# Splitting each weight unit in two separately signalled pieces, in a two-layer encoder step

**Profile.** How to read it: one execution, slowest core, us unless ns; L and a number is a source line. 1 busy time by engine, 2 the same in 40 slices (tenths; PEclk the granted TensorE clock), 3 DMA queues, 4 the chain that set the end, 5 groups by cost and what they waited for, 6 DMA issues and landing times.

```text
span 644.2 us, 10123 instructions; the slowest of 8 cores (643.0 to 644.9 us)
## 1 busy us (share of the span) xinstructions
PE 614.5 (95%) x2992; PEld 493.4 (77%) x2992; DVE 519.7 (81%) x474; ACT 473.7 (74%) x526; POOL 17.0 (3%) x36
## 2 busy tenths in 40 slices
PE   3989999989999999999999999999999999999995
PEld 2867888768787677888887788887878667788884
DVE  3669886888989478978888888887998848899884
ACT  5598767688868468867677987778777846977773
POOL 0000010000100000000000000000010000000000
PEclk9999999999999999999999999999999999999999
DMA  8999999999999988999999999999999997999960
GB/s 236 325 338 340 339 331 340 336 342 341 347 332 324 345 308 290 326 334 340 346 347 328 335 334 340 347 344 325 334 341 343 335 337 251 316 329 335 348 232 28
DMA packets 29987, 206.02 MB, mean 320 GB/s; under 512 B 3610, under 2 KB 3738, under 8 KB 5744
## 3 DMA queue, kind: packets, MB, share of 16 engines
q1 hardware_dynamic: 28176, 199.23, 91.5%
q0 software_dynamic: 1760, 6.14, 2.9%
HBM read 204.24 MB, written 1.12 MB: 319 GB/s over the span
## 4 chain that ended last, share of the span: by engine, by line
PE 73%; DMA 8%; ACT 7%; DVE 6%; issue 5%; ACTq 0%; SPq 0%; DVEq 0%
PE psum L871 23%; PE psum L882 22%; PE psum L874 22%; DMA raw<-in_weights 8%; PE psum L890 3%; DVE w_lo L711 2%; ACT w_hi L517 2%; DVE w_lo L706 2%; ACT w_hi L512 1%; PE psum L1054 1%; ACT gated L543 1%; ACT x_hi L567 1%; ACT L572 1%; PE psum L1038 1%; ACT gated L583 0%
## 5 line engine op out<-in xcount | busy, mean ns | idle before, releaser
L706 DVE TENSOR_TENSOR w_lo<-raw,w_hi 128x2048 fp32r<-128x2048 f32 x172 | 389.7, 2284 | 18.0 <-ACT w_hi L517 12.0
L517 ACT ACTIVATE w_hi<-raw 128x2048 fp32r<-128x2048 f32 x172 | 325.3, 1915 | 29.1 <-DMA raw<-in_weights 17.0
L871 PE MATMUL psum<-w_hi,x_hi 128*128 128x512 f32 x448 | 179.7, 401 | 0.8 <-ACT w_hi L517 0.8
L874 PE MATMUL psum<-w_hi,x_lo 128*128 128x512 f32 x448 | 175.0, 391 | 0.0
L882 PE MATMUL psum<-w_lo,x_hi 128*128 128x512 f32 x448 | 120.3, 390 | 0.8 <-DVE w_lo L706 0.8
L871 PEld LDWEIGHTS psum<-w_hi,x_hi 128*128 128x128 f32 x448 | 84.1, 188 | 19.9 <-issue 3.8
L882 PEld LDWEIGHTS psum<-w_lo,x_hi 128*128 128x128 f32 x448 | 84.0, 188 | 19.0 <-issue 1.2
L871 PE MATMUL psum<-w_hi,y_hi 128*128 128x512 f32 x240 | 95.1, 396 | 3.2 <-DVE y_lo L711 3.2
L874 PEld LDWEIGHTS psum<-w_hi,x_lo 128*128 128x128 f32 x448 | 84.3, 188 | 15.8
L874 PE MATMUL psum<-w_hi,y_lo 128*128 128x512 f32 x240 | 93.5, 390 | 0.0
L882 PE MATMUL psum<-w_lo,y_hi 128*128 128x512 f32 x240 | 74.0, 390 | 0.0
(11 more groups left out here) (101 smaller groups left out, 393.1 us busy)
## 6 DMA issues: line engine op xcount, KB each, us to landing
raw<-in_weights SPq DMA_DIRECT2D x187, 1024.0 KB, 14.9
cache_t<-in_cache_k_t POOLq DMA_DIRECT2D x2, 1024.0 KB, 11.7
first<-in_cache_v POOLq DMA_DIRECT2D x2, 1024.0 KB, 20.5
raw<-in_weights SPq DMA_DIRECT2D x2, 512.0 KB, 8.5
first<-in_first SPq DMA_DIRECT2D x1, 512.0 KB, 10.2
pool_w<-in_pool_w POOLq DMA_DIRECT2D x2, 256.0 KB, 7.9
x<-in_x SPq DMA_DIRECT2D x1, 448.0 KB, 16.3
cache_t<-in_final_norm POOLq DMA_DIRECT2D x1, 448.0 KB, 6.4
```

What stands on the lines that cost most here:

```text
L517: last = act.activation(w_hi[:, i % N_HI, :], raw[:, i % N_RAW, :], ACT.Copy)
L706: last = dve.tensor_tensor(w_lo[:, i % N_LO, :], raw[:, i % N_RAW, :], w_hi[:, i % N_HI, :].bitcast(f32), ALU.subtract)
L871: pe.matmul(out, a_hi, hi[:, cols], start=first, stop=False)
L874: inst = pe.matmul(out, a_lo, hi[:, cols], start=False, stop=False)
```

**Starting point.**

- time, median of 3 runs: 647.33 us
- profiled execution, slowest core: 644.2 us
- its TensorE matmuls busy: 614.5 us (95%)
- its VectorE busy: 519.7 us (81%)
- its ScalarE busy: 473.7 us (74%)
- its weight transfers, share of 16 DMA engines: 91.5%
- granted TensorE clock, mean of the cores: 0.997 to 0.999

**Computes.**

```python
def layer(x, l, conv_prefix, pool_prefix, pos0, mk, mv):
    x = x + 0.5 * swiglu_ffn(rms_norm(x, ffn_norm[l, 0]), ffn_w_in[l, 0], ffn_w_out[l, 0])
    mix, conv_state, pool_state = token_mix(rms_norm(x, mix_norm[l]), conv_prefix, pool_prefix, pos0,
                                            mix_w_in[l], conv_w[l], pool_w[l], pool_scale[l], mix_w_out[l])
    x = x + mix
    x = x + cross_attend(rms_norm(x, xattn_norm[l]), mk, mv, xattn_wq[l], xattn_wo[l])
    x = x + 0.5 * swiglu_ffn(rms_norm(x, ffn_norm[l, 1]), ffn_w_in[l, 1], ffn_w_out[l, 1])
    return x, conv_state, pool_state

# before each layer: keys and values of the memory, rms_norm(mem, mem_norm[l]) @ xattn_wkv[l]
def swiglu_ffn(h, w_in, w_out):
    g, u = jnp.split(h @ w_in, 2, axis=-1)
    return (jax.nn.silu(g) * u) @ w_out
```

**Change tried.** Each unit is split in two pieces of 128x1024. ScalarE and VectorE signal each piece by itself, VectorE waits for the rounded piece that it subtracts, and TensorE waits ahead of the products that read a piece for that piece. The counts go up by two per unit. For a kv unit the four instructions stay, and every second one signals. The very first unit keeps the piecewise signals it had.

```diff
+HALVES = (slice(0, UNIT // 2), slice(UNIT // 2, UNIT))
...
-                    sp.wait_ge(split_lo, i - N_RAW + 1)
+                    sp.wait_ge(split_lo, 2 * (i - N_RAW + 1))
...
                         if i == 0 and c < 3:
                             last.then_inc(first_hi, 1)
+                        elif c % 2:
+                            last.then_inc(split_hi, 1 if i else 2)
                 else:
-                    last = act.activation(w_hi[:, i % N_HI, :], raw[:, i % N_RAW, :], ACT.Copy)
-                last.then_inc(split_hi, 1)
+                    for cols in HALVES:
+                        act.activation(w_hi[:, i % N_HI, cols], raw[:, i % N_RAW, cols], ACT.Copy).then_inc(split_hi, 1)
...
-                if i:
-                    dve.wait_ge(split_hi, i + 1)
                 if i >= N_LO:
                     wait_used(dve, i - N_LO)
...
+                        elif c % 2 == 0:
+                            dve.wait_ge(split_hi, 2 * i + c // 2 + 1)
...
                 else:
-                    last = dve.tensor_tensor(w_lo[:, i % N_LO, :], raw[:, i % N_RAW, :], w_hi[:, i % N_HI, :].bitcast(f32),
-                                             ALU.subtract)
-                last.then_inc(split_lo, 1)
+                    for half, cols in enumerate(HALVES):
+                        dve.wait_ge(split_hi, 2 * i + half + 1)
+                        dve.tensor_tensor(w_lo[:, i % N_LO, cols], raw[:, i % N_RAW, cols], w_hi[:, i % N_HI, cols].bitcast(f32),
+                                          ALU.subtract).then_inc(split_lo, 1)
...
-                if i:
-                    pe.wait_ge(split_hi, i + 1)
                 for n, (out, a_hi, a_lo, cols, first, _) in enumerate(pieces):
                     if i == 0:
-                        pe.wait_ge(first_hi, n + 1) if n < 3 else pe.wait_ge(split_hi, 1)
+                        pe.wait_ge(first_hi, n + 1) if n < 3 else pe.wait_ge(split_hi, 2)
+                    elif n % 2 == 0:
+                        pe.wait_ge(split_hi, 2 * i + 1 + (cols.start >= UNIT // 2))
...
-                if i:
-                    pe.wait_ge(split_lo, i + 1)
...
+                    elif n % 2 == 0:
+                        pe.wait_ge(split_lo, 2 * i + 1 + (cols.start >= UNIT // 2))
```

More of the change, by code:

```diff
@@ L502, in split @@
                 if i >= N_HI:
-                    act.wait_ge(split_lo, i - N_HI + 1)
+                    act.wait_ge(split_lo, 2 * (i - N_HI + 1))
                     act.wait_ge(hi_used, i - N_HI + 1)
@@ L699, in split @@
                         elif i == 0:
-                            dve.wait_ge(split_hi, 1)
+                            dve.wait_ge(split_hi, 2)
+                        elif c % 2 == 0:
+                            dve.wait_ge(split_hi, 2 * i + c // 2 + 1)
                         last = rest(w_lo[:, i % N_LO, cols], raw[:, i % N_RAW, cols], w_hi[:, i % N_HI, cols],
@@ L704, in split @@
                             last.then_inc(first_lo, 1)
-                else:
-                    last = dve.tensor_tensor(w_lo[:, i % N_LO, :], raw[:, i % N_RAW, :], w_hi[:, i % N_HI, :].bitcast(f32),
-                                             ALU.subtract)
-                last.then_inc(split_lo, 1)
+                        elif c % 2:
+                            last.then_inc(split_lo, 1 if i else 2)
+                else:
+                    for half, cols in enumerate(HALVES):
+                        dve.wait_ge(split_hi, 2 * i + half + 1)
+                        dve.tensor_tensor(w_lo[:, i % N_LO, cols], raw[:, i % N_RAW, cols], w_hi[:, i % N_HI, cols].bitcast(f32),
+                                          ALU.subtract).then_inc(split_lo, 1)
             def rest(out, value, hi, scale=1.0):
@@ L876, in three_passes @@
                     inst.then_inc(hi_used, 1)
-                if i:
-                    pe.wait_ge(split_lo, i + 1)
                 for n, (out, a_hi, a_lo, cols, _, last) in enumerate(pieces):
                     if i == 0:
-                        pe.wait_ge(first_lo, n + 1) if n < 3 else pe.wait_ge(split_lo, 1)
+                        pe.wait_ge(first_lo, n + 1) if n < 3 else pe.wait_ge(split_lo, 2)
+                    elif n % 2 == 0:
+                        pe.wait_ge(split_lo, 2 * i + 1 + (cols.start >= UNIT // 2))
                     inst = pe.matmul(out, a_hi, lo[:, cols], start=False, stop=last)
```

**Predicted.** TensorE was taken to set the pace, so only its waits could be won: 647.3 - 3.0 (first gates) - 0.6 (before the scores) - 0.9 (first FFN) + 0.7 (longer splits) = 643.5 us, range 641.0 to 647.2.

**Outcome.** The change makes the kernel faster. Times are those of executions in which the cores of both dies held their clock; one of the four timed of the change had one die at 0.82 and is left out.

What follows compares the result with a forecast made beforehand.

Steps and rivals of the forecast that it cites:

- What bounds it: Whole kernel: TensorE, busy 614.5 of 644.2 us, sets the pace; the change can win only what TensorE waits for.
- The extra cost stays off the path: ScalarE and VectorE: up to 0.17 or 0.18 us more per unit, some 30 us each, nearly all in slack.
- I added back 0.7 us: Seams where longer splits stand ahead of an addition to x: 0.7 us of cost added to the time.
- The first gates, 3.0 us: Start of an FFN: VectorE starts about 0.9 us sooner; 3.0 of 4.4 us of waits in five places won back.
- Before the scores, 0.6 us: Before the scores VectorE stands waiting in the same way; 0.6 of the 0.9 us there won back.
- The first FFN, 0.9 us once: First FFN, bounded by the weight transfers' rate: halves shorten only the last delay, once, by about 0.9 us.

**Why the prediction was right in its sum, and where it missed.**

**The main cause.** VectorE begins on the first rounded piece, about 0.9 us sooner, and so the gates and copies behind its split reach TensorE sooner. When VectorE alone was made to wait for both pieces, with everything else left in halves, the time was 647.7 us, a ratio of 1.0002 [0.9992, 1.0012] to before. When TensorE alone was made to wait for both pieces, it stayed at 643.8 us. And with only 10 of 188 units in halves, those that VectorE splits at the start of three FFNs and before the scores of two attentions, it was 643.7 us; by the traces these units hold 3.4 of the 3.9 us gained behind the first FFN. TensorE's lost time at these five places accounts for the gain. Taken from the start of the last matmul ahead of the gap to the start of the next, less the usual step (0.23 us at the gates, 0.21 us at the scores), it was 1.09, 1.08 and 1.09 us at the gates and 0.59 us at the scores of each attention before, 4.4 us in all; after, it was 0.11, 0.21, 0.11 and twice 0.01 us (medians of eight cores). That is 4.0 us less, where everything behind the first FFN gained 3.9 us.

The prediction, 643.5 us, named this cause. That its sum came out so near the 643.3 us measured is luck, because two errors in it were opposite.

**What bounds it: right.** TensorE's busy time is 614.5 us before and after; the span shrank by idle time.

**The extra cost stays off the path: nearly right.** I bounded the cost of two pieces by 0.17 us per unit on VectorE, some 30 us in all on each engine. By mean durations it is 0.15 us (2 x 1.217 less 2.284); but two pieces run back to back take 2.35 or 2.36 us where a whole unit took 2.28 or 2.29, so 0.07 us, as the second overlaps the first's end. On ScalarE it is 1.99 or 2.00 against 1.90 or 1.91 us, 0.09 us. So VectorE's busy time grew by 10 us and ScalarE's by 13 us. The Trainium skill, "VectorE: DVE Perf Modes", section on the TRN2 errata, gives (N+151)/0.96 ns for an fp32 `tensor_tensor` add of N elements, 1224 and 2291 ns by estimate for the subtractions here; this trace agrees, with 1217 and 2284. "Vector Engine (DVE) Microarchitecture Reference" of the Trainium skill, section "Measured stream behaviour on trn2", gives some 75 ns per instruction after overlap; the 0.07 us agrees. I added back 0.7 us for places where longer splits stand ahead of an addition to `x`. Behind the first FFN the only stretch that grew was the mixing of layer 0, by 0.2 us; there TensorE's wait for the pooled values went from 0.2 to 0.5 us on core 0. With VectorE made to wait for both pieces the same longer splits cost 1.2 us, 0.7 and 0.5 us of it in the two mixings; with the early start 0.2 us is left there.

**The first gates, 3.0 us: right in size, incomplete as a mechanism.** I took 3.0 of 4.4 us that TensorE waited for a gate in five places; two of these, 1.6 us, stand in the first FFN, and 2.8 us in the other three. The second, third and fourth FFN gained 0.9, 0.8 and 0.9 us, 2.6 us in all. I described one wait, ahead of the gate. With halves only in the unit that VectorE splits ahead of that gate, the three gained about 0.5 us each; in the third and fourth FFN VectorE then stood 0.36 us at the next unit. With halves in that one too, these two came to 0.8 and 0.9 us.

**Before the scores, 0.6 us: mis-sized.** Before the products of the queries with the keys, VectorE splits units of keys and values and then copies q. The two attentions gained 0.5 and 0.9 us, 1.4 in all; halves in four units there gave 0.6 each. I took the idle time ahead of the matmuls, 0.9 us for both, and that is not what TensorE loses. Kernel before, core 3, layer 0 (PEld is the weight load):

```profile
210.69 0.11 PEld L1038 LDWEIGHTS psum<-keys_t,gated 128*32 128x32 f32 x1
...
210.90 0.38 PE L1038 MATMUL psum<-keys_t,gated 128*32 128x256 f32 x1
...
211.69 0.15 PEld L1038 LDWEIGHTS psum<-keys_t,gated 128*32 128x32 f32 x4 [0.89 <-issue]
211.72 0.42 PE L1038 MATMUL psum<-keys_t,gated 128*32 128x256 f32 x3 [0.44 <-DVE gated L816]
```

Matmuls (in sets of four) follow each other at 0.21 us here and are each shown as 0.38 us long, so the last one's tail covers part of the gap and the idle time, 0.44 us, is too short. The idle time ahead of the weight load, 0.89 us, is too long, as the loads run a step ahead of the matmuls (210.69 against 210.90). From start to start it is 0.82 us, 0.61 us beyond the usual step; over both attentions 1.2 us were lost, and none of it was after the change. The remaining 0.2 us of the 1.4 was not traced. "Perfetto Trace Analysis" of the Trainium skill, section "Identifying the Most-Contended Engine", says that the busy share of matmuls is not a good measure of how close TensorE is to roofline, because its instructions are pipelined. That is said of shares; the single gap here is told by the rows above.

**The first FFN, 0.9 us once: this step failed.** I held that halves shorten the last delay behind a transfer. (Of the 17.3 us of waits for transfers that I put in this FFN, 1.0 us stands behind it.) The first FFN ended 0.3 us later, not 0.9 sooner, and over the kernels of this study its end lay between the time before and 1.1 us later, whatever was in halves; with TensorE waiting for both pieces it was as before. Over the timed executions the span of the median core fell by 3.9 us, no more than what the later stretches gave. The timeline of ScalarE shows what stands behind the transfer of this FFN's last unit (kernel after, core 0):

```profile
132.92 2.01 ACT L521 ACTIVATE w_hi<-raw 128x1024 fp32r<-128x1024 f32 x2 [1.24 <-DMA raw<-in_weights]
134.83 0.46 ACT L586 ACTIVATE gated<-psum,rstd 112x256 f32<-112x256 f32 x1
135.31 1.28 ACT L590 ACT_TABLE_LOAD   x1
136.60 0.20 ACT L590 ACTIVATE preload<-eps 128x1 f32<-128x1 f32 x1
136.71 2.55 ACT L513 ACTIVATE w_hi<-raw,first 128x512 fp32r<-128x512 f32 x4
139.16 0.33 ACT L593 ACTIVATE y_hi<-psum 128x224 fp32r<-128x224 f32 x1
```

ScalarE goes from the transfer through both pieces, a gate, a table load and four more roundings to the eviction that TensorE waits for, with no gap. Halves do not shorten that chain: from the start of this rounding to VectorE's first addition to `x` it is 9.55 us before and 9.64 us after, on each of the eight cores within 0.01 us, as the first link is 0.09 us longer. TensorE's wait behind it, for the rest made from that eviction, is 0.94 us on this core before and 0.89 us after. When the FFN ends is thus set by when that last unit is rounded, and this scatters. That the 0.9 us was lost to this order is read from the trace; no run reordered it.

Behind the first FFN the stretches sum to -3.9 us where I had -2.9 (3.0 and 0.6 less 0.7), and the first FFN gave +0.3 where I had -0.9. So the attentions, which gave 0.8 us more than I took, and the extra cost, which was 0.5 us less, nearly made up for the first FFN.

**What to carry to other kernels.**

Splitting an instruction pays where the next engine stands for it and has something behind it in its own order that the bounding engine needs; here 10 of 188 units held 3.4 of 3.9 us. Look for these places by the idle time ahead of the middle engine's instruction, follow its order to what comes behind, and size the gain by the bounding engine's step from one start to the next, less its usual step. When one such wait is gone, look at the next instruction of the same engine: it may wait for the same producer.

**What was not expected of the hardware.**

At the gates, too, neither idle time gave TensorE's loss: 0.93 us ahead of the transposes, 1.3 us ahead of their weight load, but 1.08 us by the starts of the matmuls. The end of the transfer-paced first FFN scattered by 1.8 us over the cores of one execution before the change (143.3 to 145.1 us), and by 3.3 us with seven units in halves. And one GpSimd operation on 112x1 elements took 6.27 us on one core of the change, where another core took 0.47 us.
